# Down-projection quads of a macaron FFN: sums and residual additions by VectorE, refills and decay parameters in another order

## The diff under test

Five things. (1) In the down quads VectorE makes the four weight sums (`quad_sums`, `quad_lo`), as in the gate and up quads. (2) VectorE makes the three residual additions as well; `down_quads` of GpSimd is gone. (3) Of the seven refills at a change of group, ScalarE and VectorE make the first four around the quad before, and numbers 4, 5 and 6 in the quad that opens the group; in that quad the sums for the next come after refill 5. (4) The first two down quads keep the place of weight 6 of the quads before (in `x`, row 3), so it needn't wait for the last hidden rows; pairs 1 and 0 of `x` are loaded again later for it. (5) The decay parameters (some 25 tiny VectorE instructions, one after the other, and one exponential) are spread over down quads of the first FFN; before, they stood between its last quad and `ffn_take`.

```diff
+    def late(self):
+        return self.i is None and self.n >= QUADS + 2
...
         def weight_parts(u, s, j):
-            hi, lo = (dq_hi, dq_lo) if u.down() else (op_hi, op_lo)
+            hi, lo = (dq_hi, dq_lo) if u.late() else (op_hi, op_lo)
...
                 load_down(f, dq, QUADS + 2)
-                for q in DOWN_PAIRS:
-                    if q == 1:
-                        sp.wait_ge(f["quad_mm"], upto(f, "quad_mm", STEPS * QUADS))
...
+                x_again(2)
+                x_again(3)
                 for n in range(QUADS + 3, ALL_QUADS):
                     load_down(f, dq, n)
+                    if n == QUADS + 3:
+                        sp.wait_ge(f["quad_mm"], upto(f, "quad_mm", STEPS * (QUADS + 2)))
+                        x_again(1)
+                        sp.wait_ge(f["hid_out"], upto(f, "hid_out", 16 * (FI + 1)))
+                        x_again(0)
...
-            def add_part(f, u, n, m, h, part, evicted):
...
-            def down_quads(f):
...
# ScalarE
-                if j == 6 and u.down() and u.n == QUADS:
+                if j == 6 and u.late() and u.n == QUADS + 2:
                     act.wait_ge(f["hid_f"], upto(f, "hid_f", 2 * NC + 4 * (FI - 1)))
...
                     if j == 0 and u.later():
                         keep_p1(f, u)
+                    if u.opens_group() and j < 3:
+                        refill_hi(f, u.group(), 4 + j)
...
-                    if u.ends_before_group() and j >= 2:
+                    if u.ends_before_group() and 2 <= j < 6:
                         refill_hi(f, u.group() + 1, j - 2)
-                    if u.ends_before_group() and j == STEPS - 1:
-                        refill_hi(f, u.group() + 1, 5)
-                    if u.opens_group() and j == 0:
-                        refill_hi(f, u.group(), 6)
...
+                    if n == QUADS + 1 and j == STEPS - 1 and f["n"] == 0:
+                        lru_parameters()
...
# VectorE: quad_lo makes the second pair of sums for down quads too
-                if u.down():
-                    return
...
# quad
-                if prepare and not n.down():
+                if prepare:
                     quad_sums(f, n, 1 - s)
...
+            def lru_part(f, n):
+                if f["n"]:
+                    return
+                if n == QUADS + 1:
+                    own.done(dve.tensor_scalar(neg, lam, -1.0, None, ALU.mult))
+                    dve.tensor_tensor(e, lam, neg, ALU.max).then_inc(lru_sp, 1)
...
+                if n == QUADS + 7:
+                    own.done(dve.tensor_tensor(ser, ser, z, ALU.mult))
...
# down_quad
+                def add_part(m, h, part, evicted):
+                    dve.wait_ge(f["quad_ev"], u.count(EVICTS, upto(f, "quad_ev", evicted)))
+                    row = half(x[:, 2 * q + m, :], h)
+                    dve.tensor_tensor(row, row, part[:, :, :], ALU.add).then_inc(f["x_added"], 1)
...
                 quad_lo(f, u, s, 6)
                 if u.opens_group():
-                    refill_lo(f, g, 5)
+                    refill_lo(f, g, 4)
+                if prepare and not u.opens_group():
+                    quad_sums(f, n, 1 - s)
                 made(1)
...
                 with_p1(u2)
+                if u.opens_group():
+                    refill_lo(f, g, 5)
+                    if prepare:
+                        quad_sums(f, n, 1 - s)
                 low(0)
+                lru_part(f, u.n)
                 if u.opens_group():
                     refill_lo(f, g, 6)
-                made(2)
                 if g == 0:
                     dve.wait_ge(*x_back_again(f, q))
+                add_part(0, 1, u2, U2)
+                made(2)
                 add_bank(0, 0, 0)
...
                 add_bank(1, 1, 2)
+                add_part(1, 0, p1, U3)
                 low(3)
...
                 low(4)
+                add_part(1, 1, p1, C22)
                 refill(2)
                 made(6)
                 add_bank(0, 1, 2)
+                low(5)
                 refill(3)
-                low(5)
-                refill(4)
...
                 def end(j):
-                    if j in (3, 4, 5):
+                    if j >= 3:
                         refill_lo(f, 0, j - 3)
...
-                refill_lo(f, 0, 3)
-                refill_lo(f, 0, 4)
...
             ffn_layer(ffn["ffn1"], "ffn1")
-            lru_parameters()
```

More of the change, by code:

```diff
@@ L246, in half, with parts_of @@
             return row[:, h * TH:(h + 1) * TH].rearrange("p (a n) -> p a n", a=2)
+        def parts_of(u, s):
+            kh = u.pairs()
+            return kh, (raw_dq[kh][s] if u.down() else raw_gu[s]), sums[0][:, 0:kh, :], sums[1][:, 0:kh, :]
         def weight_parts(u, s, j):
-            kh = u.pairs()
-            raw = raw_dq[kh][s] if u.down() else raw_gu[s]
-            hi, lo = (dq_hi, dq_lo) if u.down() else (op_hi, op_lo)
-            s0, s1 = (t[:, 0:kh, :] for t in sums)
+            kh, raw, s0, s1 = parts_of(u, s)
+            hi, lo = (dq_hi, dq_lo) if u.late() else (op_hi, op_lo)
             src = (raw[:, 0, 0:kh, :], s1, raw[:, 0, kh:2 * kh, :], s0, s0, raw[:, 1, kh:2 * kh, :], s1)[j]
@@ L606, in load_ffn, with x_again @@
                 load_down(f, dq, QUADS + 2)
-                for q in DOWN_PAIRS:
-                    if q == 1:
-                        sp.wait_ge(f["quad_mm"], upto(f, "quad_mm", STEPS * QUADS))
-                    if q == 0:
-                        sp.wait_ge(f["hid_out"], upto(f, "hid_out", 16 * (FI + 1)))
+                def x_again(q):
                     i = DOWN_PAIRS.index(q)
@@ L832, in _ @@
             hidden_sums(f)
-            down_quads(f)
             pool.wait_ge(f["quad_mm"], STEPS * ALL_QUADS)
@@ L1614, in keep_p1, with refill_hi @@
                    .then_inc(f["p1_kept"], 1)
+            def refill_hi(f, g, j):
+                act.wait_ge(*refilled(f, g, j))
+                hi, _, raw = operand(j, DOWN_GROUPS[g][1])
+                act.activation(hi, raw, ACT.Copy).then_inc(f["mv_hi"], 1)
             def quad(f, u, s, prepare=True, end=None):
@@ L1634, in quad @@
                     quad_silu(f, u, 3)
[L1636 to L1639, removed]
             def last_weights_hi(f, i):
@@ L2118, in quad_sums @@
             def quad_sums(f, u, s):
-                raw = raw_gu[s]
+                kh, raw, s0, s1 = parts_of(u, s)
                 if u.later():
@@ L2123, in quad_sums @@
                 dve.wait_ge(f[f"raw_in{s}"], u.turn(16, upto(f, f"raw_in{s}", 16)))
-                dve.tensor_tensor(sums[0][:, :, :], raw[:, 1, 0:KH, :], raw[:, 1, KH:KT, :], ALU.add)\
-                   .then_inc(f["w_sum"], 1)
+                dve.tensor_tensor(s0, raw[:, 1, 0:kh, :], raw[:, 1, kh:2 * kh, :], ALU.add).then_inc(f["w_sum"], 1)
                 dve.wait_ge(f["w_sum"], u.count(4, upto(f, "w_sum", 1)))
-                dve.tensor_tensor(sums[1][:, :, :], sums[0][:, :, :], raw[:, 0, 0:KH, :], ALU.subtract)\
-                   .then_inc(f["w_sum"], 1)
+                dve.tensor_tensor(s1, s0, raw[:, 0, 0:kh, :], ALU.subtract).then_inc(f["w_sum"], 1)
             def quad_lo(f, u, s, j):
-                raw = raw_gu[s]
+                kh, raw, s0, s1 = parts_of(u, s)
                 hi, lo, src = weight_parts(u, s, j)
@@ L2140, in quad_lo @@
                 if j == 2:
-                    dve.tensor_tensor(sums[1][:, :, :], raw[:, 0, KH:KT, :], sums[1][:, :, :], ALU.subtract)\
-                       .then_inc(f["w_sum"], 1)
+                    dve.tensor_tensor(s1, raw[:, 0, kh:2 * kh, :], s1, ALU.subtract).then_inc(f["w_sum"], 1)
                 if j == 3:
-                    dve.tensor_tensor(sums[0][:, :, :], raw[:, 0, 0:KH, :], raw[:, 1, 0:KH, :], ALU.subtract)\
-                       .then_inc(f["w_sum"], 1)
+                    dve.tensor_tensor(s0, raw[:, 0, 0:kh, :], raw[:, 1, 0:kh, :], ALU.subtract).then_inc(f["w_sum"], 1)
             def quad_part(f, u, s, which, between=lambda: None):
@@ L2216, in quad, with lru_series @@
                 quad_part(f, u, s, C12, lambda: low(5))
+            lam, neg, e, den, z, z2, ser = (c_("lam", 0, LT), lrup[:, 1, :], lrup[:, 2, :], lrup[:, 3, :],
+                                            lrup[:, 0, :], lrup[:, 4, :], lrup[:, 5, :])
+            def lru_series(odd):
+                for k in odd:
+                    own.done(dve.tensor_tensor(ser, ser, z2, ALU.mult))
+                    own.done(dve.tensor_scalar(ser, ser, 1.0 / k, None, ALU.add))
+            def lru_part(f, n):
[4 more added lines that the diff above has]
+                    dve.tensor_tensor(e, lam, neg, ALU.max).then_inc(lru_sp, 1)
+                if n == QUADS + 2:
+                    dve.wait_ge(lru_sp, 2)
+                    own.done(dve.tensor_scalar(den, e, 2.0, None, ALU.add))
+                    own.done(dve.reciprocal(den, den))
+                    own.done(dve.tensor_tensor(z, e, den, ALU.mult))
```

(19 more changed lines are left out.)

## The computation

```python
D_MODEL, D_FF = 1024, 2816
def swiglu(x, w_gate, w_up, w_down):
    return (jax.nn.silu(x @ w_gate) * (x @ w_up)) @ w_down
# trunk_layer:
x = x + 0.5 * swiglu(rmsnorm(x, g_ffn1), w1_gate, w1_up, w1_down)
...
x = x + 0.5 * swiglu(rmsnorm(x, g_ffn2), w2_gate, w2_up, w2_down)
# rg_lru: the part that depends on lam alone is the "decay parameters"
log_a = -LRU_C * r * jax.nn.softplus(-lam)
```

## The kernel as it stood

| | us |
|---|---|
| time, median of 3 runs (lowest to highest) | 2228.3 (2228.14 to 2229.11) |
| the profiled execution's own time | 2233.29 |
| its span in the profile | 2231.5 |
| TensorE matmul busy | 2129.9 (95%) |
| VectorE (DVE) busy | 1549.9 (69%) |
| ScalarE (ACT) busy | 774.5 (35%) |
| GpSimd (POOL) busy | 754.5 (34%) |

### Profiler output for the unedited kernel

One profiled execution on the slowest core, in us unless ns is written; L12 is line 12 of the kernel. 1 busy time (PEld: TensorE's weight loads), 2 busy tenths in 40 slices (PEclk: granted clock), 3 DMA queues, 4 the chain that ended last, 5 costly groups with the idle time before them and its releaser, 6 DMA issues. The chain is left out here.

```text
span 2231.5 us, 39345 instructions
## 1 busy us (share of the span) xinstructions
PE 2129.9 (95%) x15452; PEld 2017.5 (90%) x15452; DVE 1549.9 (69%) x2109; ACT 774.5 (35%) x1342; POOL 754.5 (34%) x675
## 2 busy tenths in 40 slices
PE   6899999998998999999999999998999999989998
PEld 6799999998998888877898888988999999989997
DVE  7977767767668678799626155269777777776684
ACT  6422322333324224557402034144223223333332
POOL 1111111114455146768635320521121111244562
PEclk9999999999999999999999999999999999999999
DMA  3322322345423031143411062313223223454322
GB/s 139 108 87 98 118 95 98 116 170 205 148 94 126 19 138 38 68 135 102 173 38 58 19 242 79 129 46 115 80 98 135 78 98 126 175 191 148 108 95 81
DMA packets 69336, 246.31 MB, mean 110 GB/s; under 512 B 8167, under 2 KB 20455, under 8 KB 54119
## 3 DMA queue, kind: packets, MB, share of 16 engines
q1 hardware_dynamic: 66272, 241.38, 29.9%
q10 hardware_dynamic: 2951, 3.35, 0.5%
HBM read 178.41 MB, written 63.51 MB: 108 GB/s over the span
## 5 line engine op out<-in xcount | busy, mean ns | idle before, releaser
L913 PE MATMUL ps<-act_hi,op_hi 128*128 128x272 f32 x1712 | 498.4, 291 | 43.5 <-issue 21.1
L914 PE MATMUL ps<-act_lo,op_hi 128*128 128x272 f32 x1712 | 498.8, 291 | 0.0
L915 PE MATMUL ps<-act_hi,op_lo 128*128 128x272 f32 x1712 | 498.1, 291 | 0.0
L913 PE MATMUL ps<-t_hi,op_hi 128*128 128x272 f32 x1392 | 402.3, 289 | 0.2 <-DVE hid_t L2080 0.2
L915 PE MATMUL ps<-t_hi,op_lo 128*128 128x272 f32 x1392 | 402.1, 289 | 0.0
L914 PE MATMUL ps<-t_lo,op_hi 128*128 128x272 f32 x1392 | 402.0, 289 | 0.0
L781 POOL TENSOR_TENSOR hid_o<-hid_o 128x544 f32<-128x544 f32 x80 | 122.2, 1527 | 799.7 <-DMA hid<-hid_o 636.8
L913 PEld LDWEIGHTS ps<-act_hi,op_hi 128*128 128x128 f32 x1712 | 327.8, 191 | 46.4 <-issue 31.3
L1596 ACT ACTIVATE op_hi<-sums 128x512 fp32r<-128x512 f32 (+2 forms) x232 | 139.0, 599 | 600.4 <-DVE sums L2144 214.5
L914 PEld LDWEIGHTS ps<-act_lo,op_hi 128*128 128x128 f32 x1712 | 327.5, 191 | 0.0
L915 PEld LDWEIGHTS ps<-act_hi,op_lo 128*128 128x128 f32 x1712 | 327.1, 191 | 0.0
(11 more groups left out here) (348 smaller groups left out, 4069.2 us busy)
## 6 DMA issues: line engine op xcount, KB each, us to landing
raw_gu<-in_w_gu SPq DMA_DIRECT2D x40, 1024.0 KB, 5.6
w_raw<-in_w_plain SPq DMA_DIRECT2D x54, 512.0 KB, 3.3
hid_t<-hid_o SPq DMA_DIRECT2D x20, 1088.0 KB, 4.8
hid<-hid_o SPq DMA_DIRECT2D x20, 1088.0 KB, 4.0
raw_dq<-in_w_dq SPq DMA_DIRECT2D x8, 1024.0 KB, 4.8
ck_T<-in_ck SPq DMA_DIRECT2D x8, 1024.0 KB, 6.7
cv_n<-in_cv SPq DMA_DIRECT2D x8, 1024.0 KB, 5.3
act_raw<-hid SPq DMA_DIRECT2D x6, 1088.0 KB, 7.2
```

The source lines that it names most:

```text
L913: pe.matmul(out, wh, ah, start=(first and n == 0), stop=False, skip_group_check=goes_on)
L914: pe.matmul(out, wh, al, start=False, stop=False, skip_group_check=goes_on)
L915: ins = pe.matmul(out, wl, ah, start=False, stop=end, skip_group_check=goes_on)
```

## Measured

The kernel needs nearly the same time, 0.39% more.

The changed kernel takes 2236.38 us (median of 5 runs), the kernel before 2229.11 us in the same runs: a ratio of 1.0039, 95% interval 1.0024 to 1.0053, so it is 0.39% slower. (The ratio is taken over all the runs of both; the two medians alone give 1.0033.) Its profiled execution took 2236.06 us, with a span of 2233.9 us; the profiled one of the kernel before (2233.29 us) had been 4 to 5 us above that kernel's medians, so the two spans lie closer together than the times.

A forecast was written before the change was run, and what follows sets the result against it. TensorE was taken to bound the down quads except around the refills, where VectorE is nearly full. Openings saving 12 us, decay parameters saving 4.4 and the last group costing 8 gave about -8 us: 2220 us, range 2204 to 2238.

The forecast's parts named there:

- the openings gain: Quads opening a group: fewer refills ahead and weight 6 not waiting save 4 us idle, 2 clock per FFN, 12 in all.
- VectorE's extra work: Down quads: sums and additions add 5 us per four-pair quad, free in ordinary ones, and 3.8 us per last-group quad.
- the last group: Last group's four down quads per FFN: of four times 3.8 us perhaps 4 us reach TensorE, a loss of 8 in all.
- The decay parameters: First FFN's down stage: taking them from in front of the first eviction saves 4.4 us.

## Looking back

### Why the prediction was wrong

The forecast was 2220 us, faster; measured were 2236 us, 0.39% slower. The cause is the new order of the refills, the operands that ScalarE and VectorE split anew for each group of four down quads. With them alone put back in the old order, and VectorE keeping the weight sums and the residual additions, the kernel took 2223.2 us: 0.25% faster than the kernel before, where the changed kernel is 0.39% slower.

**The step that failed: "the openings gain", 12 us.** It was reasoned that three of seven refills leave the crowded stretch ahead of the first down quad, that weight 6 there no longer waits for the last hidden rows, and that the lag is worked off in the quad behind: 4 us of idle time and 2 of clock saved in each FFN. Instead the second FFN's down stage, in which the decay parameters play no part, became 8.0 us longer (225.1 to 233.1). The first half came true: the old wait of 7.84 us had ended, at 520.09, with ScalarE's copy of a result (519.39 to 519.99), which stood in its queue behind a weight that waited for the last hidden rows and behind two refills, and that wait is gone. But the quad that the refills moved into, the one that opens the group, can't take the lag. Its step 6, the last of seven, accumulates into a bank that VectorE must first have evicted (taken the result out of); this eviction stands on VectorE behind refills 4, 5 and 6, and so the opening of the first FFN has waits of 0.74, 1.67 and 6.78 us, 9.2 in all where it had 7.84. The changes of group fare alike: their waits at step 6 are 5.3 and 5.1 us, where the longest wait at these changes had been 2.7. Nor is there a sign of a gain from weight 6: with it in its new place and the refills in the old order, the opening of the first FFN has waits of 1.37, 0.52, 2.61 and 2.80 us, 7.3 in all against 7.84, and the second FFN's down stage is as long as before (225.1 us).

**The largest part is a wait across two queues.** In the quad that opens a group ScalarE makes the high part of refill 6 behind a weight that waits for VectorE's sum, which VectorE makes behind refill 5; then VectorE idles 2.01, 1.58 and 1.15 us per FFN for refill 6, with the eviction that TensorE awaits behind it. Moving that one ScalarE copy ahead of the weight took 8.0 us back, to 2228.4 us, of the 13 between the changed kernel and the old order (by the ratios 0.40 of 0.64%). What else of the order makes up the remaining 5 us wasn't isolated; with that copy moved, up to three refills still stand ahead of the evictions, and waits of 3.7 to 6.0 us at step 6 remain.

**VectorE's extra work: mis-sized, and not the cause.** By the prediction eight of the twelve quads alone add four times 5 and four times 3.8 us, 35 us per FFN, of which the last group was to pass 4 to TensorE. The two rows below, one of each kernel, cover the down quads of the first FFN (505 to 735 us; PE, PEld, DVE, ACT, POOL, PEclk, DMA, GB/s). Before:

```profile
505.00:735.00 230.00, 209.93 (x1618) 207.81 (x1617) 165.62 (x208) 80.72 (x120) 119.26 (x95) 0.97 0.38 134
```

After:

```profile
505.00:735.00 230.00, 208.88 (x1589) 206.41 (x1588) 185.78 (x298) 79.51 (x119) 4.22 (x6) 0.96 0.38 134
```

VectorE has 90 instructions more, a few of them decay parameters, and is busy only 20.2 us longer. Over the whole span it has 168 more, the 72 additions and 96 sums of both FFNs, and is busy 41.9 us longer (1549.9 to 1591.8); at what they take with GpSimd idle (0.72 us an addition, 0.42 to 0.69 a sum) they are some 105 us. Much of the reason shows in its low parts of weights made from sums. Before (line 2135, first FFN's down quads, ns min/median/max):

```profile
L2135 DVE TENSOR_TENSOR op_lo<-sums,op_hi x34: 417/1084/1521, 507.7 to 710.1; 128x384 fp32r<-128x384 f32 x12, 128x256 fp32r<-128x256 f32 x12, 128x512 fp32r<-128x512 f32 x10
```

After:

```profile
L2103 DVE TENSOR_TENSOR op_lo<-sums,op_hi x36: 411/552/693, 507.6 to 716.0; 128x512 fp32r<-128x512 f32 x12, 128x384 fp32r<-128x384 f32 x12, 128x256 fp32r<-128x256 f32 x12
```

The median fell from 1084 to 552 ns once GpSimd no longer worked beside them; with sums and additions given back to GpSimd in the changed kernel, VectorE's busy time went back to 1550.6 us. Nor did TensorE pay: with the refills in the old order and VectorE making sums and additions, the waits of the last group are 5.1 us in the first FFN, and 5.0 with only the decay parameters spread and GpSimd at work. Both kernels take the same time (ratios 0.9975 and 0.9973). And under the new order, giving both kinds of work back to GpSimd changed nothing (2236.5 us).

**The decay parameters: right, a little undersized.** Forecast 4.4 us; spread alone they gave 0.27% (0.18 to 0.37), 6 us. That gain is inside the measured result, which is why the first FFN waits no longer than before (20.8 us against 22.6) and the second 4.3 us more (16.6 to 20.9).

**The ledger**, in per cent of the time before: decay spread -0.27, new refill order +0.64 (1.0039 against 0.9975), the rest (VectorE for GpSimd, place of weight 6) together +0.02, within the noise. These are differences of ratios whose intervals reach 0.09 to 0.15 to either side; weight 6 alone was not run.

One thing stays open, another in part. With GpSimd making only the additions (2245.2 us), or only the sums (2240.7 us), the kernel was slower than with both or neither. With the additions alone there, VectorE's sums took up to 1.74 us instead of 0.69, but that this is what lengthened the waits wasn't shown, and the sums alone weren't followed further. And the kernel with refill 6 moved ahead waits as long as the one with only the decay spread (33.3 and 33.1 us in both FFNs), yet takes 7 us longer. The two profiled executions differ by 8.6 us, of which 5.8 lie in the two down stages (455.6 against 449.8 us), most of that in slower matmuls: 121 there start 0.20 to 0.26 us after the one before, against 80, where an ordinary one starts 0.12 us after it. Why its waits are followed by more of them wasn't separated.

### What to carry to other kernels

Before moving work from ahead of a stage into it, look in that stage for the first instruction of the bottleneck engine that needs something from the queue the work joins; here it was one eviction, six steps in. For each moved instruction go through both queues in order: a copy that depends on nothing, placed behind one that waits for the other engine, makes that other engine wait in turn. And the busy time that leaves a helper engine is not what arrives on the other one: if the two had been slowing each other down, take the price from stretches where one of them works alone.

### What the runs showed of the hardware

VectorE's subtractions of two SBUF operands took up to 2.8 times as long beside GpSimd. In the down quads of the kernel before, those of 256 elements took 0.41 to 0.43 us with GpSimd idle; the 35 that by their spans in the trace overlapped for most of their length with GpSimd's additions and sums took up to 1.18 us, in the median 1.06. The Trainium skill, SBUF — State Buffer, section Who interferes with whom, says that such a VectorE instruction contends with a GpSimd instruction that reads SBUF; the trace agrees. VectorE's evictions of 544 elements, which read one operand from PSUM, where the matmuls' results lie, took 0.71 to 0.73 us with and without GpSimd beside them.

The long waits cost more than their length. After those of 5.1 to 6.8 us the first matmul took 0.56 or 0.57 us, after single ones of 2.5 and 2.7 us 0.36 us; two waits of 2.61 and 2.80 us, with 9 us between their ends, also ended in a matmul of 0.57 us. The length of one wait doesn't settle it: in one and the same kernel 0.37 us came behind a wait of 3.81 us and 0.57 behind one of 3.82. In the 20 us that hold the wait of 6.78 us the granted clock is 0.83 on average, so a part of them ran at 1.2 GHz and not at 2.4. In the second FFN's down stage the waits grew by 4.3 us and the stage by 8.0; 66 of its matmuls, against 41 before, start 0.20 to 0.26 us after the one before them instead of 0.12, which is 2.7 us of the rest. The Trainium skill, TensorE: Matmul & The Clock Gate, section What's actually happening, describes these two levels and a clock that follows how busy TensorE has recently been; the rows agree in kind.
